# The norms of a two-layer hybrid decoder: factors spread by broadcast matmuls, statistics read in PSUM, a halved last tile and dummy matmuls

**Profiler page.** One profiled execution on the slowest core, in us unless ns is written; L12 is line 12 of the kernel. 1 busy time (PEld: TensorE's weight loads), 2 busy tenths in 40 slices (PEclk: granted clock), 3 DMA queues, 4 the chain that ended last, 5 costly groups with the idle time before them and its releaser, 6 DMA issues.

```text
span 1008.0 us, 11441 instructions
## 1 busy us (share of the span) xinstructions
PE 971.9 (96%) x4308; PEld 800.2 (79%) x4308; DVE 595.4 (59%) x751; ACT 389.4 (39%) x581; POOL 1.1 (0%) x24
## 2 busy tenths in 40 slices
PE   5999999699999999999999999999999999999994
PEld 4787878488888888888888889788888888888883
DVE  5899999556656655556433338775466555432333
ACT  5748931454433334334222226453343333321220
POOL 0000000000000000000000000000000000000000
PEclk9999999699999999999999999999999999999997
DMA  6220201012232322231232242222323322223212
GB/s 254 93 77 7 84 8 76 1 42 85 85 124 83 122 86 83 87 121 57 86 104 88 95 143 86 84 84 83 125 83 96 112 83 70 86 86 114 86 57 84
DMA packets 15288, 88.50 MB, mean 88 GB/s; under 512 B 1696, under 2 KB 1824, under 8 KB 8224
## 3 DMA queue, kind: packets, MB, share of 16 engines
q1 hardware_dynamic: 15264, 88.19, 25.6%
HBM read 86.09 MB, written 2.10 MB: 87 GB/s over the span
## 4 chain that ended last, share of the span: by engine, by line
PE 95%; DVE 2%; ACT 1%; issue 1%; DMA 0%; DVEq 0%; SPq 0%; ACTq 0%
PE bank L796 28%; PE bank L797 28%; PE bank L798 28%; PE bank L854 2%; PE bank L853 2%; PE bank L855 2%; PE bank L862 1%; PE bank L895 1%; PE bank L868 1%; DVE out_sb L787 0%; DMA x_res<-x 0%; DVE conv_out L650 0%; PE bank L973 0%; PE bank L978 0%; PE bank L977 0%
## 5 line engine op out<-in xcount | busy, mean ns | idle before, releaser
L796 PE MATMUL bank<-h_hi,w_hi 128*128 128x512 f32 x832 | 326.6, 393 | 12.3 <-DVE w_lo L551 11.0
L797 PE MATMUL bank<-h_lo,w_hi 128*128 128x512 f32 x832 | 324.8, 390 | 0.0
L798 PE MATMUL bank<-h_hi,w_lo 128*128 128x512 f32 x832 | 324.8, 390 | 0.0
L520 DVE TENSOR_TENSOR w_lo<-w_raw,w_hi 128x2048 fp32r<-128x2048 f32 (+2 forms) x89 | 180.2, 2027 | 104.1 <-ACT w_hi L310 102.5
L310 ACT ACTIVATE w_hi<-w_raw 128x2048 fp32r<-128x2048 f32 (+2 forms) x88 | 148.8, 1695 | 209.8 <-PE bank L798 209.8
L796 PEld LDWEIGHTS bank<-h_hi,w_hi 128*128 128x128 f32 x832 | 156.9, 189 | 46.4 <-issue 13.0
L797 PEld LDWEIGHTS bank<-h_lo,w_hi 128*128 128x128 f32 x832 | 156.9, 189 | 33.2 <-issue 0.7
L798 PEld LDWEIGHTS bank<-h_hi,w_lo 128*128 128x128 f32 x832 | 156.8, 188 | 32.7
L797 PE MATMUL bank<-u_lo,w_hi 128*128 128x512 f32 x416 | 162.8, 391 | 0.0
L796 PE MATMUL bank<-u_hi,w_hi 128*128 128x512 f32 x352 | 136.9, 389 | 0.0
L798 PE MATMUL bank<-u_hi,w_lo 128*128 128x512 f32 x352 | 136.9, 389 | 0.0
(11 more groups left out here) (122 smaller groups left out, 810.4 us busy)
## 6 DMA issues: line engine op xcount, KB each, us to landing
w_raw<-w_up SPq DMA_DIRECT2D x44, 1024.0 KB, 4.8
w_raw<-w_down SPq DMA_DIRECT2D x32, 704.0 KB, 4.1
w_raw<-w_pw SPq DMA_DIRECT2D x11, 1024.0 KB, 5.6
x_res<-x SPq DMA_DIRECT2D x4, 512.0 KB, 7.7
out<-out_sb SPq DMA_DIRECT2D x8, 256.0 KB, 2.7
w_raw<-w_pw SPq DMA_DIRECT2D x2, 512.0 KB, 6.0
w_raw<-w_pool SPq DMA_DIRECT2D x2, 512.0 KB, 3.7
band_raw<-band SPq DMA_DIRECT2D x1, 800.0 KB, 5.8
```

What stands on the lines that cost most here:

```text
L520: V.tensor_tensor(w_lo[s][:, 0:columns], w_raw[s][:, 0:columns], as_f32(w_hi[s][:, 0:columns]), SUB).then_inc(w_split[s], 1)
L796: M.matmul(dst, a, hi, start=start, stop=False)
L797: M.matmul(dst, a, lo, start=False, stop=False)
L798: return M.matmul(dst, b, hi, start=False, stop=stop)
```

**Old kernel.**

| what | us |
|---|---|
| median of 3 runs | 1009.12 (1008.51 to 1009.58) |
| the profiled execution's own time | 1009.79 |
| its span, first to last instruction | 1008.0 |
| TensorE busy | 971.9 (96%) |
| VectorE busy | 595.4 (59%) |
| ScalarE busy | 389.4 (39%) |
| GpSimd busy | 1.1 (0%) |

**Computes.**

```
layer 0 mixer:  a = h @ w_pw1 + b (1024 -> 2048); u = a[:1024] * sigmoid(a[1024:])
                u = causal depthwise conv of 31 taps (u); u = silu(layernorm(u))
                out = u @ w_pw2 + b
layer 1 mixer:  trailing-window means over 2/4/8/16 tokens minus the token, a 256x256 map per channel group, scaled
both layers:    up = h @ w_up (1024 -> 2 x 2816); act = causal conv of 3 taps (up[:2816])
                out = (silu(act) * up[2816:]) @ w_down (2816 -> 1024)
end:            rmsnorm(x) * final_norm
```

**Patch.**

- **Factors.** The diagonal tiles go. `spread` now runs four matmuls whose stationary operand is one column of `root_tok`, broadcast to 128x128, and whose moving operand is the identity.
- **Statistics read in PSUM.** The matmuls of the mean use `mean_w` (1/1024) for ones, and VectorE subtracts bank 7 itself; the scaling reads bank 4 itself. ScalarE's copies to `mean` and `rstd` go. In layer 1's second norm ScalarE still copies to `rms`.
- **LayerNorm's sums.** `sum_for_mean` of chunks 4 and 5 moves between the two last groups of taps. GpSimd adds the squares of the first three pairs of chunks, VectorE none; TensorE sums the last two chunks each for itself.
- **Last tile.** The eighth tile is made in two halves of 256 tokens, in banks 1 and 2. The first half's statistic and spread lie between matmuls of the second half. Each half has its own update, square, root, reciprocal and eight output operations and DMAs. For the last chunk the square goes to TensorE directly and not through `sumsq`.
- **Dummies.** `keep_busy(n)` runs n float32 matmuls of 128 columns into bank 3: 13 when the first part of x has landed, 8 after the mean, 6 after the spread.

```
@@ constants, tiles
+BANK_IDLE = 3
+BANKS_LAST = [(1, 4, 5), (2, 6, 7)]
+        mean_w = place("mean_w", [P, P], f32)
+        root_last = place("root_last", [P, BLOCKS], f32)
-        mean = place("mean", [P, T], f32, o)
-        rstd = place("rstd", [P, T], f32, o + 2048)
...
@@ sync
-            for c in range(KD):
-                sp.wait_ge(out_ready, c + 1)
-                sp.dma_start(out[:, c, :], out_sb[:, c, :]).then_inc(out_stored, 16)
+            for h in range(2):
+                for c in range(KD):
+                    sp.wait_ge(out_ready, KD * h + c + 1)
+                    sp.dma_start(out[:, c, h * HT:(h + 1) * HT], out_sb[:, c, h * HT:(h + 1) * HT]).then_inc(out_stored, 16)
@@ gpsimd
+            nc.gpsimd.memset(mean_w[:, :], 1.0 / D).then_inc(consts_set, 1)
...
+            for pair in range(PW1_STEPS - 1):
+                pool.wait_ge(dev_squared, 2 * pair + 2)
+                nc.gpsimd.tensor_tensor(dev_sq[:, 2 * pair, :], dev_sq[:, 2 * pair, :], dev_sq[:, 2 * pair + 1, :], ADD).then_inc(dev_paired, 1)
@@ scalar
-            act.wait_ge(mean_mm, 1)
-            nc.scalar.activation(mean[:, :], bank[BANK_MEAN][:, :], ACT.Copy, scale=1.0 / D).then_inc(mean_ready, 1)
...
-            read_spread(0, rstd)
...
-            act.wait_ge(stat_mm, 5)
-            root_by_token(2, 0)
-            read_spread(2, rms)
+            act.wait_ge(summed, S_DOWN[1] + KD - 1)
+            for h in range(2):
+                act.wait_ge(half_updated, h + 1)
+                nc.scalar.activation(sq[:, 1, h * HT:(h + 1) * HT], x_res[:, KD - 1, h * HT:(h + 1) * HT], ACT.Square).then_inc(half_squared, 1)
+                act.wait_ge(half_stat, h + 1)
+                nc.scalar.activation(root_last[:, 2 * h:2 * h + 2], bank[BANKS_LAST[h][1]][:, 0:2], ACT.Sqrt, scale=1.0 / D, bias=eps[:, 0:1]).then_inc(half_root, 1)
@@ vector
-                for j in range(BLOCKS):
-                    V.tensor_scalar(factor_diag[:, j * P:(j + 1) * P], ident[:, :], root_tok[:, j:j + 1], None, MUL).then_inc(diag_set, 1)
...
-            dve.wait_ge(mean_ready, 1)
-            for pair in range(PW1_STEPS + 1):
-                if pair < PW1_STEPS:
-                    for c in (2 * pair, 2 * pair + 1):
-                        V.tensor_tensor(conv_out[:, c, :], conv_out[:, c, :], mean[:, :], SUB).then_inc(centred, 1)
-                if pair:
-                    dve.wait_ge(dev_squared, 2 * pair)
-                    V.tensor_tensor(dev_sq[:, 2 * pair - 2, :], dev_sq[:, 2 * pair - 2, :], dev_sq[:, 2 * pair - 1, :], ADD).then_inc(dev_paired, 1)
+            dve.wait_ge(mean_mm, 1)
+            for c in range(KD):
+                V.tensor_tensor(conv_out[:, c, :], conv_out[:, c, :], bank[BANK_MEAN][:, :], SUB).then_inc(centred, 1)
             clear_sums()
             spread_factors(0)
+            dve.wait_ge(spread_mm, 1)
...
-                V.tensor_tensor(conv_out[:, c, :], conv_out[:, c, :], rstd[:, :], MUL).then_inc(normed, 1)
+                V.tensor_tensor(conv_out[:, c, :], conv_out[:, c, :], bank[BANK_SUM][:, :], MUL).then_inc(normed, 1)
...
-            spread_factors(2)
-            for c in range(KD):
-                V.scalar_tensor_tensor(out_sb[:, c, :], x_res[:, c, :], col("final", c), rms[:, :], MUL, MUL).then_inc(out_ready, 1)
+            for h in range(2):
+                at_half = slice(h * HT, (h + 1) * HT)
+                dve.wait_ge(half_mm, h + 1)
+                V.tensor_tensor(x_res[:, KD - 1, at_half], bank[BANKS_LAST[h][0]][:, at_half], x_res[:, KD - 1, at_half], ADD).then_inc(half_updated, 1)
+                dve.wait_ge(half_root, h + 1)
+                V.reciprocal(root_last[:, 2 * h:2 * h + 2], root_last[:, 2 * h:2 * h + 2]).then_inc(half_factor, 1)
+                dve.wait_ge(half_spread, h + 1)
+                for c in range(KD):
+                    V.scalar_tensor_tensor(out_sb[:, c, at_half], x_res[:, c, at_half], col("final", c), bank[BANKS_LAST[h][2]][:, at_half], MUL, MUL).then_inc(out_ready, 1)
@@ tensor
+                    if i == PW1_STEPS - 1 and t == 0:
+                        sum_for_mean(PW1_STEPS - 2)
...
+            def spread_blocks(dst, factors, blocks):
+                for j in blocks:
+                    last = M.matmul(dst[:, j * P:(j + 1) * P], factors[:, j:j + 1].broadcast_to([P, P]), ident[:, :], start=True, stop=True, skip_group_check=True)
+                return last
             def spread(n):
-                pe.wait_ge(diag_set, BLOCKS * (n + 1))
-                M.matmul(bank[BANK_SUM][:, :], ones[:, :], factor_diag, start=True, stop=True).then_inc(spread_mm, 1)
+                pe.wait_ge(tok_factor, n + 1)
+                spread_blocks(bank[BANK_SUM], root_tok, range(BLOCKS)).then_inc(spread_mm, 1)
+            def keep_busy(n):
+                for _ in range(n):
+                    M.matmul(bank[BANK_IDLE][:, 0:P], ones[:, :], ones[:, :], start=True, stop=True)
...
             pe.wait_ge(consts_set, CONSTS)
+            pe.wait_ge(x_loaded[0], 16)
+            keep_busy(13)
...
-            sum_for_mean(PW1_STEPS - 2)
             sum_for_mean(PW1_STEPS - 1)
+            keep_busy(8)
-            for pair in range(PW1_STEPS):
+            for pair in range(PW1_STEPS - 1):
                 pe.wait_ge(dev_paired, pair + 1)
-                last = sum_by_token(dev_sq[:, 2 * pair, :], start=pair == 0, stop=pair == PW1_STEPS - 1)
+                sum_by_token(dev_sq[:, 2 * pair, :], start=pair == 0, stop=False)
+            for c in (KD - 2, KD - 1):
+                pe.wait_ge(dev_squared, c + 1)
+                last = sum_by_token(dev_sq[:, c, :], start=False, stop=c == KD - 1)
             last.then_inc(dev_summed, 1)
             spread(0)
+            keep_busy(6)
...
+            def stat_half(h):
+                dst = bank[BANKS_LAST[h][1]]
+                pe.wait_ge(half_squared, h + 1)
+                for b in range(2):
+                    at_block = slice((2 * h + b) * P, (2 * h + b + 1) * P)
+                    M.matmul(dst[:, b:b + 1], sumsq[:, at_block], ones[:, 0:1], start=b == 0, stop=False, skip_group_check=True)
+                    last = M.matmul(dst[:, b:b + 1], sq[:, 1, at_block], ones[:, 0:1], start=False, stop=True, skip_group_check=True)
+                last.then_inc(half_stat, 1)
+            def last_half(h):
+                dst, at_half = bank[BANKS_LAST[h][0]][:, h * HT:(h + 1) * HT], slice(h * HT, (h + 1) * HT)
+                if h == 0:
+                    pe.wait_ge(x_updated, X_DOWN[1] + KD - 2)
+                for s in range(2):
+                    pe.wait_ge(w_split[s], M_DOWN[1] + KD)
+                    for k in range(DOWN_K):
+                        kk = s * DOWN_K + k
+                        last = three_passes(dst, s, k * P, u_hi[:, kk, at_half], u_lo[:, kk, at_half], kk == 0, kk == KF - 1)
+                        if h == 1 and (s, k) == (0, 8):
+                            pe.wait_ge(summed, S_DOWN[1] + KD)
+                            stat_half(0)
+                        if h == 1 and (s, k) == (1, 3):
+                            spread_half(0)
+                last.then_inc(half_mm, 1)
...
-            pe.wait_ge(summed, (KD + 1) * 5)
-            sum_by_token(sumsq[:, :], start=True, stop=True).then_inc(stat_mm, 1)
-            spread(2)
+            pe.wait_ge(drained[2], DRAINED_UP[1] + UP_STEPS)
+            for h in range(2):
+                last_half(h)
+            stat_half(1)
+            spread_half(1)
```

More of the change, by code:

```diff
@@ L500, in _ @@
                     m = M_DOWN[1] + 2 * j + 1
[L501 to L507, removed]
-            act.wait_ge(stat_mm, 5)
-            root_by_token(2, 0)
-            read_spread(2, rms)
+                    round_unit(0, m, DOWN_UNIT)
+                    act.wait_ge(x_updated, X_DOWN[1] + 2 * j + 1)
+                    round_x(2 * j, None, S_DOWN[1] + 2 * j, 0)
+                    round_unit(1, m, DOWN_UNIT)
+            act.wait_ge(summed, S_DOWN[1] + KD - 1)
[4 more added lines that the diff above has]
+                nc.scalar.activation(root_last[:, 2 * h:2 * h + 2], bank[BANKS_LAST[h][1]][:, 0:2], ACT.Sqrt, scale=1.0 / D, bias=eps[:, 0:1]).then_inc(half_root, 1)
         @block.vector
@@ L710, in down_step @@
                 m = M_DOWN[layer]
-                for t in range(2):
+                for t in range(len(columns)):
                     e = 2 * j + t
-                    if columns[t]:
-                        split_unit(0, m + e + 1, columns[t])
+                    split_unit(0, m + e + 1, columns[t])
                     dve.wait_ge(unit_done[1], m + e + 1)
@@ L721, in down_step @@
                         V.tensor_scalar(chunk(x_res, e), chunk(x_res, e), pool_shift[:, bass.ds(e, 1)], None, ADD).then_inc(shifted, 1)
-                    if columns[t]:
-                        split_unit(1, m + e + 1, columns[t])
+                    split_unit(1, m + e + 1, columns[t])
             for layer in range(DEPTH):
@@ L782, in _ @@
```

(30 more changed lines are left out.)

16 lines of the change are left out of this document (8 added, 8 removed).

**After the run.** Change in run time: -0.61%.

The changed kernel took 1003.46 us (median of 5 runs, 1000.97 to 1003.69) against 1008.90 of the kernel before on the same chip (1008.51 to 1009.58): a ratio of 0.9939, interval 0.9928 to 0.9951. Forecast were 1001.7 us, range 998.2 to 1004.8. The medians lie 5.4 us apart, where 7.4 were forecast from the median of 1009.12 that was known then. The profiled execution took 1002.9 us with a span of 1001.1, 6.9 less than the 1008.0 before.

A forecast was written before the change was run, and what follows sets the result against it. TensorE was taken as full outside start, LayerNorm and end, with VectorE's queue bounding the start's gain. Terms -1.80 + 0.35 - 1.55 - 2.1 + 0.1 - 2.4 = -7.4 us gave a median of 1001.7 us, range 998.2 to 1004.8.

The forecast's parts named there:

- Start: First norm: dummies warm TensorE's clock, VectorE's reciprocal loses its wait; 1.80 us gained, bounds 1.0 to 1.8.
- Mean and PSUM operands: LayerNorm's mean: ScalarE's copy goes, VectorE reads PSUM at no extra cost; 0.6 us gained, then eaten by the sums.
- Statistics: LayerNorm's sums: eight more one-column pieces at the low clock eat the mean's gain and shorter VectorE queue; 0.35 us lost.
- Factors: LayerNorm, behind the reciprocal: four diagonals and ScalarE's copy go, broadcast spread costs about the same; 1.55 us gained.
- Cold matmuls behind it: First matmuls behind LayerNorm's spread: spread and six dummies warm the clock; 2.1 us gained, bounds 0.3 and 2.4.
- The second rival: Behind LayerNorm's spread: dummies don't lift the clock before the first chunks, 1.8 of 2.1 us stay lost; 1003.5 us, chance 0.22.
- a clock of 1.00 within three: Sign behind LayerNorm's spread: granted clock at 1.00 (2.4 GHz) within three real matmuls, the first coming 3.0 us earlier.
- Second spread: Layer 1's second norm: spread of 8 x 0.12 against 0.86 us, ahead of the same ScalarE copy; 0.1 us lost.
- Last tile: End of the kernel: halves hide the first half's update and outputs under the second's matmuls; 2.4 us gained, bounds 0.8 and 3.2.
- GpSimd as the bound: Rival in LayerNorm's sums: slow GpSimd adds; whole gain gone at 3.8 us an add, 1011.3 us at 4.5; chance 0.03.
- the clock did not hold through LayerNorm: Denies the rival that the clock holds through LayerNorm, turning +0.35 into -1.95: 998.2 us, chance 0.12.

The follow-up runs named there:

- the first set: The change and its four x variants, measured on one chip with the kernel before; the change took 1003.46 us there.
- y1_again: The changed kernel once more, unaltered, as reference for a later set: 1001.99 us, ratio 0.9931 to the kernel before.
- y4_two_two: The change with GpSimd adding two pairs of squares and VectorE the last two, 32 one-column pieces instead of 40: 999.71 us, ratio 0.9910.
- the z set: Three versions of the change with two pairs added on GpSimd, two on VectorE, and 8 dummies behind the spread: 1000.34, 999.01 and 996.96 us.
- x1_no_start: The changed kernel without the 13 dummy matmuls at the start and the wait in front of them: 1002.53 us, ratio 0.9941.
- x4_whole_tile: The change with the last tile in one piece, broadcast spread and PSUM reads kept: 1003.76 us, ratio 0.9951.
- x3_seven: The changed kernel with seven dummies behind the spread instead of six: 1002.24 us, ratio 0.9938.
- z1_eight: The change with two pairs added on GpSimd, two on VectorE, and 8 dummies behind the spread instead of 6: 1000.34 us, ratio 0.9913.
- z3_two_queues: The change with pairs split two and two, 8 spread dummies, earlier second-half update, and ScalarE issuing every second second-half output transfer: 996.96 us, ratio 0.9890.
- y3_hold: The change with 15 dummies behind the mean, two behind each of four groups of one-column pieces, 8 behind the spread: 1002.33 us, ratio 0.9923.
- y2_start_only: The kernel before with only the 13 start dummies and their wait for the first tile of x: 1008.22 us, ratio 0.9990.

**Why the prediction came out as it did.**

The time lies within the range, 1.8 us above the forecast in the first set and 0.3 above it in y1_again's. Its sum of -7.4 came out as -6.9 in the profiled execution. In part that is luck: misses of +0.5 us at the start and +1.6 at the cold matmuls stand against -0.9 in the statistics and -0.8 in the last tile, and the two largest hang on when the clock changed in this one execution. By its terms:

- **Start**, -1.80 forecast, -1.50 at the reciprocal and -1.27 at the mean measured. The mechanism held: VectorE's queue is the bound, its wait of 1.80 is gone. The size was off because the split itself started 0.38 us later (28.25, not 27.87). Over the 11 profiles with the dummies (a) is 29.80 to 30.74, in the two without 31.26 and 31.95; so 1.80 was no firm upper bound either, as the split moves by some tenths from profile to profile. In the change the moved sum of the mean then gave 0.2 us back: chunk 7 had to be drained first.
- **Mean and PSUM operands**, as forecast: eight subtractions in 4.87 us, 0.60 each, the same as from SBUF. The Trainium skill (VectorE: DVE Perf Modes, "Rules for kernel authors") leaves two ways for elementwise work on matmul output, to read PSUM or, for many operations, to copy it to SBUF first. Here, with float32 subtractions, eight reads of a bank cost no more, and the trace does not bear the copy out.
- **Statistics**, +0.35 forecast, -0.52 measured. GpSimd's add took 1.25 us where 1.3 was taken from bounds of 0.69 to 2.4. What differed was the fall of the clock: 4.8 us after the last dummy piece, beyond the 2.9 to 4.5 taken from the earlier trace rows. Over the five executions with these statistics (b) runs from 10.68 to 11.95, 11.36 on average: as long as before. That the gain is eaten there was right: the four profiles with 32 pieces (y4_two_two and the z set) have 8.70 to 10.23. Those take GpSimd's third add away together with the eight pieces, and no run parts the two.
- **Factors**, -1.55 forecast, -1.54 measured: a broadcast operand costs no extra time, 2.08 us for eight pieces. The parts written there add up to 1.67 (0.93 + 0.07 + 0.67), not 1.55; the spread took as long as the old one.
- **Cold matmuls behind it**, -2.1 forecast, -0.48 measured: the step that failed in the profiled execution. The prediction let the spread and the six dummies, 4.8 us of matmuls, count towards a rise after 5.1 to 5.9 us; the clock rose 9.2 us after the spread began. The second rival named the outcome: six dummies end 0.55 us before the first chunk arrives, and 10 of the 12 cold matmuls stay, where a clock of 1.00 within three was the sign to look for. With every matmul at the full clock (c) is 11.30, so the worth, 13.61 - 11.30 = 2.31, was rightly bounded; whether it is had changes from one execution to the next. In the five profiles with six dummies behind the spread of LayerNorm at 1.2 GHz, the clock rose 4.0 and 4.4 us after the spread began (y4_two_two, x1_no_start), and there nothing was cold, or 9.0 to 9.5 us after it (x4_whole_tile, the change, y1_again). In the last three TensorE had stood idle for 0.55 us in between. With seven or eight it rose after 2.9 to 6.1 us in all five, with at most two cold matmuls. That agrees with a gap that spoils the rise. But in x3_seven, z1_eight and z3_two_queues the rise came before six dummies would have ended, so the added ones are not its reason, and the medians show no difference between six and seven or eight. A rival that no run tests is that the moment of the rise does not hang on these instructions alone; for it speaks that the stretches at 1.2 GHz have only five different lengths in the 13 profiles (last section). So the cause stays open.
- **Second spread**, +0.1 forecast; its whole stretch, with 763.97 us of other work, came out 0.08 longer.
- **Last tile**, -2.4 forecast, -3.17 measured. Counted from the update of the last tile but one, TensorE's end (17.8), the first outputs (15.3) and the late update (18.5 against 18.6) came as worked out. Cheaper were the time from the last output to the end, 2.85 us against 3.2, and the last statistic and spread, both at the full clock, for which 0.3 us had been set aside. The list of transfers (size, median us from issue to landing), first before, then the change, shows that half rows land sooner:

```profile
out<-out_sb SPq DMA_DIRECT2D x8, 256.0 KB, 2.7
...
out<-out_sb SPq DMA_DIRECT2D x16, 128.0 KB, 1.8
```

Of the other rivals, GpSimd as the bound needed 3.8 us an add and is out at 1.25; the clock did not hold through LayerNorm in any profile, not even in y3_hold.

**What to carry to other kernels.**

Count a chain of small dependent steps rung by rung, from the row of each; where a copy, a diagonal or a queued operation stood on it, its own duration came back to about 0.1 us. A step whose price hangs on the clock comes out differently from one execution to the next: give it a chance of its own, and compare stages within profiles before medians. Splitting the last tile makes new queues, an update behind outputs and 16 issues on one engine, and these were worth another 1.3 us of (d) in the profiles.

**What was not expected of the hardware.**

- One-column pieces cost 0.13 us at 2.4 GHz and 0.22 at 1.2, and the clock fell amid them though TensorE was never idle (y3_hold, at 186.3, with wide dummies between them).
- From profile to profile the clock rose 4.0 to 9.5 us after the start of the same spread with the same six dummies behind it, and fell 2.3 to 5.0 us after the end of the same 16 dummy pieces.
- The stretches at 1.2 GHz that begin in LayerNorm have only five different lengths in the 13 profiles, from 6.8 us (y4_two_two, z3_two_queues) to 20.5 (before, y2_start_only). The same instructions in this stage gave three of them (x1_no_start, the change, x4_whole_tile).
- A plain add of two 128x512 f32 tiles took 1.25 us on GpSimd and 0.6 to 0.7 on VectorE.
